# An encoder layer with sixteen experts: prompt rows gathered for four experts at once, and another order of the first loads

### What is the reference?

```
mod = silu(c) @ w_ada + b_ada                  # six vectors of 1024 for each group
h   = rms_norm(x, norm1_g) * (1 + sc1) + sh1
qa, ka, va, qb, kb, vb, ga, gb = split(h @ w_in)   # w_in is 1024 x 3584, q/k/v are its first 1536 columns
x   = x + gt1 * ((sigmoid(ga) * attn_a + sigmoid(gb) * attn_b) @ w_out)
h2  = rms_norm(x, norm2_g) * (1 + sc2) + sh2
g, idx = top_k(softmax(h2 @ w_router).T, n_tokens * 2 // 16)   # 32 prompt and 128 sample rows per expert
xe  = h2[idx]
ye  = (silu(xe @ w_gate) * (xe @ w_up)) @ w_down * g           # for each of 16 experts, d_ff 2048
x   = x + gt2 * scatter_add(ye, idx);  y = rms_norm(x)
```

### Which lines change?

The first three chunks of w_ada get places of their own, so the three chunks of w_in are issued right behind w_ada with no wait; the split of w_in, which writes where w_ada stood, waits for the AR matmuls instead. The second tile of x and the tables are issued behind w_in. The list of steps stays as it is. In the expert part the prompt rows of experts 1 to 4, 5 to 8, 9 to 12 and 13 to 15 are gathered by one indirect load of 128 rows each, at experts 0, 3, 7 and 11. TensorE turns them in eight 128-column transposes behind gate and up number 12 and 13 of these experts, VectorE modulates them in 128-column operations, and GpSimd splits 32 columns of them for each next expert in a pair of operations of its own, for which TensorE waits (`xp_ready`) at the start of an expert. Expert 0's prompt rows are handled as before.

```diff
...
         V = at(23552, 2, NT, P)
         R3, R4 = 28160, 40448
         RH = 29184
-        ada_slot = {c: o for c, o in enumerate([0, 4096, 10240, 14336])}
+        wqkv = [at(o, KD, 512) for o in (0, 4096, 10240)]
+        ada_slot = {c: o for c, o in enumerate([R3, R3 + CH, R3 + 2 * CH, 14336])}
         ada_slot.update({c: RH + CH * (c % 2) for c in range(4, 12)})
-        wqkv = [at(ada_slot[c], KD, 512) for c in range(3)]
         wqs = [half_words(R3 + CH * c, 2, CH) for c in range(3)]
         brow = at(20480, 8, RELW)
         relb = at(26700, 8, P)[0:33]
...
         hidT = [half_words(B + 2560 * n, 2, KF, SLOTS) for n in range(2)]
         xeT = [half_words(B + 5120 + 1280 * n, 2, KD, SLOTS) for n in range(2)]
-        xeS, xeP = at(B + 7680, D), at(B + 8704, D)[0:CAP_P]
+        xeS, xeP = at(B + 7680, D), at(B + 8704, D)
+
+        xpT = at(B + 8704, KD, P)
         yeS = at(B + 9728, D)
         sil = at(B + 10752, 2, SLOTS)
-        xe32 = at(B + 11072, 2, 3, SLOTS)
+        xe32 = at(B + 11072, 2, 3, CAP_S)
         hid32 = at(B + 12032, 4, SLOTS)
         xs32, xp32 = at(B + 10752, KD, CAP_S), at(B + 11776, KD, CAP_P)
         gt2S = at(B + 12672, D)
...
         idx = [sb("idx_p", [CAP_P, NE], U32), sb("idx_s", [CAP_S, NE], U32)]
         idx4 = sb("idx4_p", [P, NE], U32)
         gv = [sb("gv_p", [P, NE]), sb("gv_s", [CAP_S, NE])]
-        gidx = [sb("gidx_p", [CAP_P, 1], U32), sb("gidx_s", [CAP_S, 1], U32)]
+        idxG = sb("idx_g", [P, 4], U32)
+        gidx = [sb("gidx_p", [P, 1], U32), sb("gidx_s", [CAP_S, 1], U32)]
         sidx = [sb("sidx_p", [P, 1], U32), sb("sidx_s", [CAP_S, 1], U32)]
         ps = ctx.enter_context(nc.psum_tensor("ps", [P, 8, 512], F32))
...
         hi_done, lo_done = sem("hi_done"), sem("lo_done")
         prod_done, hid_done = sem("prod_done"), sem("hid_done")
         xe_mod = sem("xe_mod")
+        gi_ready, xp_done, xp_mod, xp_high, xp_ready = [sem(n) for n in ("gi_ready", "xp_done", "xp_mod", "xp_high", "xp_ready")]
         nf_in = sem("nf_in")
         cidx, high = sem("cidx"), sem("high")
         gat = [sem("gat_p"), sem("gat_s")]
...
         DOWN = (1, 0, 2, 3)
         xe_groups = [(0, 3), (3, 6), (6, 8)]
+        fours = {0: 0, 3: 1, 7: 2, 11: 3}
+
+        def gathered(e):
+
+            return sum(1 for k in fours if k <= e)
...
                 sp.dma_start(vec[r:r + n, :], src).then_inc(small_in, 16)
             sp.dma_start(relc[:], rel_bias).then_inc(small_in, 16)
             sp.dma_start(oneh, onehot).then_inc(small_in, 16)
-            for t in range(2):
-                sp.dma_start(xt[:, t], token_rows(x_d, t)).then_inc(x_in[t], 16)
+            sp.dma_start(xt[:, 0], token_rows(x_d, 0)).then_inc(x_in[0], 16)
             for c in range(4):
                 sp.dma_start(at(ada_slot[c], KD, 512), ada_v[:, :, c * 512:(c + 1) * 512]).then_inc(ada_in[c], 16)
-            sp.wait_ge(t_done, job_at[(("AR", 0), 0)] + 1)
-            sp.dma_start(wqkv[0], win_v[:, :, 0:512]).then_inc(win_in[0], 16)
+            for c in range(3):
+                sp.dma_start(wqkv[c], win_v[:, :, c * 512:(c + 1) * 512]).then_inc(win_in[c], 16)
+            sp.dma_start(xt[:, 1], token_rows(x_d, 1)).then_inc(x_in[1], 16)
             sp.dma_start(gains[:, 0], qg[0].partition_broadcast(P)).then_inc(table_in, 16)
             sp.dma_start(gains[:, 1], kg[0].partition_broadcast(P)).then_inc(table_in, 16)
             sp.dma_start(snk[:], sink[0].partition_broadcast(P)).then_inc(table_in, 16)
...
             sp.dma_start(tabs[:, 1], rope_s).then_inc(table_in, 16)
             sp.dma_start(tabs[:, 2], rope_c).then_inc(table_in, 16)
             sp.dma_start(tabs[:, 3], rope_s).then_inc(table_in, 16)
-            for c in range(1, 3):
-                sp.wait_ge(t_done, job_at[(("AR", c), 0)] + 1)
-                sp.dma_start(wqkv[c], win_v[:, :, c * 512:(c + 1) * 512]).then_inc(win_in[c], 16)
             for k in range(3):
                 a, b = [(0, 3), (3, 6), (6, 8)][k]
...
                 d0, d1 = xe_groups[n]
                 src = xe32[:, (3 * par + n) % 2, 0:d1 - d0]
                 gp.wait_ge(xe_mod, mods + n + 1)
-                gp.tensor_tensor(xeT[par][:, 0, d0:d1], src,
-                                 ones[:, 0:d1 - d0].unsqueeze(2).to_broadcast([P, d1 - d0, SLOTS]), ALU.mult).then_inc(high, 1)
+                dst = xeT[par][:, :, d0:d1, 0:CAP_S]
+                gp.tensor_tensor(dst[:, 0], src,
+                                 ones[:, 0:d1 - d0].unsqueeze(2).to_broadcast([P, d1 - d0, CAP_S]), ALU.mult).then_inc(high, 1)
                 gp.wait_ge(high, highs)
-                gp.tensor_tensor(xeT[par][:, 1, d0:d1], src, xeT[par][:, 0, d0:d1], ALU.subtract)\
-                    .then_inc(xe_ready, 1)
+                gp.tensor_tensor(dst[:, 1], src, dst[:, 0], ALU.subtract).then_inc(xe_ready, 1)
+
+            def split_prompt_rows(e, par):
+
+                src = xpT[:, :, CAP_P * (e % 4):CAP_P * (e % 4) + CAP_P]
+                dst = xeT[par][:, :, :, CAP_S:SLOTS]
+                gp.wait_ge(xp_mod, 2 * gathered(e - 1))
+                gp.tensor_tensor(dst[:, 0], src, ones[:, 0:KD].unsqueeze(2).to_broadcast([P, KD, CAP_P]), ALU.mult)\
+                    .then_inc(xp_high, 1)
+                gp.wait_ge(xp_high, e)
+                gp.tensor_tensor(dst[:, 1], src, dst[:, 0], ALU.subtract).then_inc(xp_ready, 1)
             def split_hidden(e, p, highs, par):
...
                 if not last:
                     gp.wait_ge(xe_done, 3 * e + 3)
-                    for b in range(2):
-                        gp.wait_ge(gat[b], 16 * e + 16)
-                        gp.tensor_copy(gidx[b][:], idx[b][:, e + 1:e + 2]).then_inc(cidx, 1)
-                    gp.wait_ge(cidx, 4 * e + 4 if first else 4 * e + 2)
+                    gp.wait_ge(gat[1], 16 * e + 16)
+                    gp.tensor_copy(gidx[1][:], idx[1][:, e + 1:e + 2]).then_inc(cidx, 1)
+                    if e in fours:
+                        gp.wait_ge(gat[0], 16 * gathered(e))
+                        if first:
+                            gp.wait_ge(gi_ready, 4)
+                        else:
+                            gp.wait_ge(xp_ready, e)
+                        gp.tensor_copy(gidx[0][:], idxG[:, fours[e]:fours[e] + 1]).then_inc(cidx, 1)
+                    gp.wait_ge(cidx, copies(e))
                     turn(0)
-                    gather()
+                    gather_rows(1)
+                    if e in fours:
+                        gather_rows(0)
                 for p in range(KF // 2):
                     n = p if last else p + min(max(p - 3, 0), 3)
                     if last and p == 6:
-                        scatter(e - 1, 4 * e)
+                        scatter(e - 1, copies(e - 1) + 2)
                     split_hidden(e, p, h0 + n, par)
                     if p in (3, 4, 5) and not last:
                         split_rows(3 * e + 3, h0 + n + 1, p - 3, 1 - par)
+                    if p == 6 and not last:
+                        split_prompt_rows(e + 1, 1 - par)
                 if not first and not last:
-                    scatter(e - 1, 4 * e + 2)
+                    scatter(e - 1, copies(e))
             expert_pool(0, 0, first=True)
             for e in range(1, NE - 1):
...
                     c = s[1]
                     ac.wait_ge(win_in[c], 16)
                     for a, z in ((0, CH // 2), (CH // 2, CH)):
+                        ac.wait_ge(t_done, job_at[(("AR", c), 0)] + 1)
                         ac.activation(wqs[c][:, 0, a:z], wqkv[c].rearrange("p k n -> p (k n)")[:, a:z], ACT.Copy).then_inc(wq_hi, 1)
                 if k == "HL":
                     t = s[1]
...
                 ve.wait_ge(xe_done, g0 + n + 1)
                 ve.wait_ge(xe_ready, g0 + n - 1)
                 for d in range(d0, d1):
-                    o = (d - d0) * SLOTS
-                    for g, a, z in ((1, 0, CAP_S), (0, CAP_S, SLOTS)):
-                        ins = ve.tensor_scalar(xe32[:, (3 * par + n) % 2, d - d0, a:z], ps[:, 6 + n % 2, o + a:o + z],
-                                               A2[:, d, g:g + 1], modT[:, 24 + d, g:g + 1], ALU.mult, ALU.add)
+                    o = (d - d0) * CAP_S
+                    ins = ve.tensor_scalar(xe32[:, (3 * par + n) % 2, d - d0], ps[:, 6 + n % 2, o:o + CAP_S],
+                                           A2[:, d, 1:2], modT[:, 24 + d, 1:2], ALU.mult, ALU.add)
                 ins.then_inc(xe_mod, 1)
+
+            def modulate_group(e, n):
+
+                ve.wait_ge(xp_done, 2 * fours[e] + n + 1)
+                for d in range(4 * n, 4 * n + 4):
+                    ins = ve.tensor_scalar(xpT[:, d], ps[:, 7 - n, (d - 4 * n) * P:(d - 4 * n + 1) * P],
+                                           A2[:, d, 0:1], modT[:, 24 + d, 0:1], ALU.mult, ALU.add)
+                ins.then_inc(xp_mod, 1)
+
+            def group_indices():
+
+                ve.wait_ge(idx_ready, 5)
+                for j in range(4):
```

(51 more changed lines are left out.)

### What does the profiler show before the change?

One profiled execution on the slowest core, in us unless ns is written; L12 is line 12 of the kernel. 1 busy time (PEld: TensorE's weight loads), 2 busy tenths in 40 slices (PEclk: granted clock), 3 DMA queues, 4 the chain that ended last, 5 costly groups with the idle time before them and its releaser, 6 DMA issues.

```text
span 2380.6 us, 54919 instructions
## 1 busy us (share of the span) xinstructions
PE 2320.5 (97%) x23918; PEld 1689.0 (71%) x23918; DVE 1644.9 (69%) x2053; ACT 1217.2 (51%) x1542; POOL 1114.4 (47%) x703
## 2 busy tenths in 40 slices
PE   8999999999999999979999999999999999999996
PEld 3554676665444457768888888888888888888874
DVE  4765565475222455868787888798788878887875
ACT  4323555575111235445556656555655565556554
POOL 0000111123332314657576677677567766766642
PEclk9999999999999999979999999999999999999998
DMA  9102101502112355568899899989999998999896
GB/s 339 37 18 75 50 1 37 178 2 79 43 48 54 98 168 154 167 228 309 318 326 323 310 335 329 321 317 321 338 313 336 323 327 313 332 329 321 316 328 245
DMA packets 252583, 524.09 MB, mean 220 GB/s; under 512 B 8588, under 2 KB 57853, under 8 KB 252221
## 3 DMA queue, kind: packets, MB, share of 16 engines
q1 hardware_dynamic: 241692, 488.51, 58.4%
q0 software_dynamic: 10656, 32.12, 4.7%
HBM read 492.29 MB, written 28.31 MB: 219 GB/s over the span
## 4 chain that ended last, share of the span: by engine, by line
PE 92%; DVE 3%; DMA 2%; ACT 1%; issue 1%; SPq 1%; POOL 0%; DVEq 0%; POOLq 0%; ACTq 0%
PE ps L1757 24%; PE ps L1758 23%; PE ps L1759 23%; PE ps L1934 4%; PE ps L1946 4%; PE ps L2135 4%; PE ps L1915 3%; PE ps L1925 1%; DVE arena L1593 1%; PE ps L2081 1%; PE ps L1834 1%; PE ps L1786 1%; DMA arena<-w_in 1%; PE ps L1955 1%; PE ps L1872 1%
## 5 line engine op out<-in xcount | busy, mean ns | idle before, releaser
L1757 PE MATMUL ps<-arena 128*128 128x160 bf16 (+4 forms) x5624 | 1394.6, 267 | 3.0 <-DVE arena L1642 2.7
L1759 PE MATMUL ps<-arena 128*128 128x160 bf16 (+4 forms) x5624 | 1394.6, 267 | 0.9 <-issue 0.9
L1758 PE MATMUL ps<-arena 128*128 128x160 bf16 (+4 forms) x5624 | 1394.7, 267 | 0.0
L1593 DVE TENSOR_TENSOR arena<-arena 128x2048 bf16<-128x2048 f32 x379 | 931.2, 2461 | 179.5 <-ACT arena L936 179.0
L936 ACT ACTIVATE arena<-arena 128x2048 bf16<-128x2048 f32 x384 | 726.7, 1904 | 219.4 <-PE ps L1759 179.1
L1757 PEld LDWEIGHTS ps<-arena 128*128 128x128 bf16 x5624 | 551.0, 98 | 155.4 <-issue 14.0
L1759 PEld LDWEIGHTS ps<-arena 128*128 128x128 bf16 x5624 | 551.0, 98 | 153.3 <-issue 1.1
L1758 PEld LDWEIGHTS ps<-arena 128*128 128x128 bf16 x5624 | 551.1, 98 | 140.1 <-issue 0.3
L846 POOL TENSOR_TENSOR arena<-arena 128x320 bf16<-128x320 f32 x128 | 275.5, 2152 | 10.0
L843 POOL TENSOR_TENSOR arena<-arena,ones 128x320 bf16<-128x320 f32 x128 | 194.6, 1520 | 140.6 <-DVE arena L1642 140.4
L1183 ACT ACTIVATE arena<-ps 128x160 f32<-128x160 f32 x256 | 77.5, 303 | 319.6 <-PE ps L1759 319.6
(11 more groups left out here) (256 smaller groups left out, 2226.4 us busy)
## 6 DMA issues: line engine op xcount, KB each, us to landing
arena<-w_e_gate SPq DMA_DIRECT2D x64, 2048.0 KB, 8.9
arena<-w_e_up SPq DMA_DIRECT2D x64, 2048.0 KB, 9.6
arena<-w_e_down SPq DMA_DIRECT2D x64, 2048.0 KB, 9.0
arena<-w_ada SPq DMA_DIRECT2D x12, 2048.0 KB, 9.1
arena<-w_in SPq DMA_DIRECT2D x30, 512.0 KB, 5.2
arena<-x_sample SPq DMA_DIRECT2D x16, 512.0 KB, 3.6
arena<-w_in SPq DMA_DIRECT2D x3, 2048.0 KB, 16.2
arena<-w_out SPq DMA_DIRECT2D x2, 2048.0 KB, 9.5
```

Source lines behind the costliest of these rows:

```text
L1593: ve.tensor_tensor(lo, stage_half(kind, a), hi, ALU.subtract).then_inc(lo_done, 1)
L1757: pe.matmul(out, w_hi, x_hi, start=start, stop=False)
L1758: pe.matmul(out, w_hi, x_lo, start=False, stop=False)
L1759: return pe.matmul(out, w_lo, x_hi, start=False, stop=stop)
```

### What were the times without the change?

| | |
|---|---|
| median of 3 runs | 2379.2 us (2378.38 to 2379.95) |
| profiled execution: time, span | 2382.7 us, 2380.6 us |
| TensorE (PE) busy | 2320.5 us, 97% |
| VectorE (DVE) / ScalarE (ACT) / GpSimd (POOL) busy | 69% / 51% / 47% |
| share of the last-ending chain | PE 92%, DVE 3%, DMA 2% |
| DMA rate from 20 to 32 us of the span | 387 GB/s |
| granted TensorE clock, 20 to 32 us / 48 to 63 us | 1.00 / 0.92 |

### What happened to the run time?

Change in run time: +0.63%.

The changed kernel took 2395.6 us (median of 4 runs, 2391.95 to 2397.95), the kernel before beside it 2379.6 us. The ratio is 1.0063, with a 95% interval of 1.005 to 1.0075: slower by 16.0 us.

What follows compares the result with a forecast made beforehand. TensorE was taken to set the time, with the start deciding: 20.5 us delay + 3 clock - 6.9 expert transposes + 1 expert 0 wait = +17.6 us, so 2396.8 us, range 2387 to 2404.

Steps and rivals of the forecast that it cites:

- The landing of the tile: Start, load queue: x's second tile, last behind three w_in chunks (16.3 us) and taking 1.4 us itself, lands near 46.7 us.
- The rival to this forecast: Start: x's second tile shares the rate or its wait is hidden, about 2371 us; faster by over 0.2% given 0.06.
- The chain behind it: Start: modulation copies begin at 48.8 us, the chain repeats without DMA waits, w_in products begin about 60.7, 23 us late.
- 3 us for the clock: Start: TensorE idles some 25 us before the w_in products, its clock should fall, so 3 us were added.
- the removed 2.50 us wait: Start: TensorE's wait for w_in goes, taken off the 23 us delay to leave 20.5 us.
- The expert part: TensorE, experts: 120 small transposes at 0.10 us go, 32 wide ones at 0.16 us come, -6.9 us.
- Expert 0: End of expert 0: GpSimd's new split has no down products to cover it, a wait of about 1 us.

### Why was the prediction right, and where its terms were off?

**The outcome and its cause.** I had forecast 2396.8 us, slower by 17.6, and 2395.6 us came, slower by 16.0. The cause I had named is the one that the runs show: the load of x's second tile was moved behind three 2 MB chunks of w_in, ScalarE takes the norm of that tile ahead of the copies of the modulation's products, and so stood 23.21 us waiting for it. With only that load put back ahead of w_ada the kernel took 2372.9 us, 8.8 us less than the kernel before, where the whole change cost 16.0 us more; with the changed loads alone it took 2404.9 us, 23.2 us more; with the changed experts alone 2373.8 us, 7.9 us less. The two parts add up to +15.3 us, close to the whole. With the tile still loaded last, but its norm moved behind the copies of the modulation's products, it took 2387.1 us, 5.4 us more than the kernel before: so some 10 us of the loss are the chain that queued behind the norm.

**The landing of the tile.** Forecast 46.7 us, from the last w_ada chunk at 30.4 us and the queue's 387 GB/s; its norm began at 46.55 us. That fits loads served in the order of issue. The Trainium skill, "DMA: Bandwidth & Descriptors", section "Two DMAs through the same engine are not ordered", says that within one queue of one DMA engine descriptors start in order, but that an earlier one need not have finished writing when a later one completes; the landing agrees with the start in order. The rival to this forecast, that the tile would share the rate with w_in or its wait be hidden, would have given 2371 us; it did not come about, and with the tile put back ahead, so that nothing waited for it, the kernel took 2372.9 us.

**The chain behind it.** Forecast: copies at 48.8 us, products with w_in at about 60.7 us. Measured: 48.03 and 62.42 us. The norm's square and root took 1.5 us and not 2. The step that failed is that the chain would repeat at full clock: it took 14.4 us and not 11.9. The granted clock was 0.50 from 31 to 54 us, so the first of its two modulation products took 3.64 us instead of 1.92, and the transposes before it 1.84 instead of 1.02. I had put 3 us for the clock, but on the products with w_in; the old row itself shows 1.25 us more for them behind a wait of 2.50 us (15.51 against 2 x 7.13). In the changed kernel they ran at full speed, 20.87 us for all 48 records. In place of a loss they regained 4.3 us: the 2.50 us wait, and mostly the part of the old 15.51 us at the low clock.

**What I had left out.** I had counted the removed 2.50 us wait in full, as if no other engine stood near. But VectorE, whose splits of w_in and table products come before its norm of the third tile, sets when that tile is turned. TensorE left the products with w_in 20.4 us late, waited 1.28 us for this norm and 0.56 us for VectorE once more, and was 23.2 us late at the attention's products (468.7 against 445.5 us). Where x's tile was put back it left the products with w_in 4.2 us early, waited 1.29 us, and was 1.9 us early at the same place. The misses cancelled, which is luck: the start was forecast at 23.5 us, 20.5 for the delay and 3 for the clock, and measured 23.2 us, with other terms.

**The expert part.** Forecast -6.9 us from fewer transposes; the steps between scatters fell by 12.6 us. The term was mis-sized: I priced a 32-column transpose at 0.10 us from where the first of them started, and gave the gap ahead of it to the 128-column ones. With the small ones gone the group of transposes fell from 0.78 to 0.38 us for three, so they had cost 0.13 us each, and a step from one expert's scatter to the next with its eight fell by 1.15 us (82.03 to 80.88), not by 0.80. The 128-column ones cost 0.87 us for eight (81.75 less 80.88), not the 1.28 us that I had taken. By these two prices all fifteen experts and four groups come to about -13.8 us, an estimate, where my sum had -6.9.

**Expert 0.** Forecast a wait of 1 us. In the changed kernel TensorE waited 2.9 us for VectorE ahead of the turning of four experts' rows, and 2.8 us for GpSimd's split at the start of expert 1, against one wait of 2.7 us before; with the changed experts alone the second was 6.2 us. So the net of the expert part was -7.9 us, against the -5.9 us of my sum: a larger gain and a larger loss. Of the 3.4 us between the two waits 1.9 are one operation of GpSimd's split, 2.60 against 0.67 us: it was long in the two traces where it began behind a 128x2048 operation of VectorE's and short in the two where it began ahead of it.

**What stays open.** The other 1.5 us between the waits of 2.8 and 6.2 us; and the spread of the changed kernel, 2391.95 to 2397.95 us where the kernel before has 2378.38 to 2380.44. Two causes would fit. One is the time that TensorE spends at its low clock behind the long idle stretch: the traces of the whole change and of the loads alone have one and two slow modulation products, and their products with w_in begin at 62.42 and 64.79 us. The other is expert 0. From the router's products to the first scatter the changed kernel lost a net 0.5 us on the kernel before, the kernel with the late norm 2.3, that with the experts alone 5.5 and that with the tile put back 6.8 us, all with the same expert code. The spreads speak rather for the second: with the tile put back, without the long idle stretch, four runs lay 8.0 us apart; with the loads alone, which keeps the idle stretch and has the old expert code, four runs lay 2.7 us apart. No run isolated either.

### What carries over to other kernels?

Before a load is moved back in a queue, look for every engine that waits for it and at what else stands behind that wait in the engine's own order: here a 0.5 MB tile that the first product did not need for itself held the modulation's copies on ScalarE, and so everything, for 23 us. Work taken off the engine that bounds a stage is best priced by a whole group of instructions, from the one before it to the one behind it, since gaps belong to the price. And a removed wait counts only as far as the next engine on the chain is ahead: of 4.2 us won by TensorE at the start 1.9 were left once it had met VectorE, which had had some 2 us to spare.

### What did the hardware show that I had not expected?

Behind its 128-column transposes TensorE's weight loads stood idle for 0.17 us before the first load of a 32-partition transpose, in all 45 groups of the kernel before. Timeline, and waits of the weight loads (total, times, longest):

```profile
1310.57 0.26 PEld L2111 LDWEIGHTS ps<-ident,arena 32*128 32x128 f32 x3 [0.17 <-issue]
```

```profile
PEld ps L2111 <- issue: 7.5, 45, 0.2
```

The thirteen steps from scatter to scatter that lost their small transposes had 39 of these groups, so 6.5 of the 15.0 us that these transposes took there were such gaps. Whether the width or the number of partitions makes the gap, no run tells apart.

The stretch at the lower clock behind the idle time was not of one length: the modulation product at 55 us took 1.92 us in one trace, at a granted clock of 1.00, and 3.64 us in another, at 0.50, though TensorE had stood idle for nearly the same time (23.3 and 22.2 us).

And one operation of GpSimd's on the same 128x256 elements took 0.67 us in two traces and 2.60 and 2.71 us in two others. It was long where it began 0.11 and 0.40 us behind a 128x2048 operation of VectorE's, and short where it began 0.17 and 0.27 us ahead of it.
